# Moving the gate's part of the adaLN projection from block 0 to the last block

**Trace summary.** One profiled execution on the slowest core, in us unless ns is written; L12 is line 12 of the kernel. 1 busy time (PEld: TensorE's weight loads), 2 busy tenths in 40 slices (PEclk: granted clock), 3 DMA queues, 4 the chain that ended last, 5 costly groups with the idle time before them and its releaser, 6 DMA issues.

```text
span 939.1 us, 13346 instructions; the slowest of 8 cores (929.1 to 939.1 us)
## 1 busy us (share of the span) xinstructions
PE 874.3 (93%) x4888; PEld 738.8 (79%) x4888; DVE 614.3 (65%) x1164; ACT 390.5 (42%) x711; POOL 376.2 (40%) x211
## 2 busy tenths in 40 slices
PE   0378999999999999999999999999999999899995
PEld 0357877877877877877877898888888799899995
DVE  4876785558766768776666733774775764745744
ACT  2446744443433442433442443433524523535551
POOL 1653775412224412223310573361561551534672
PEclk9678999999999999999999999999999999999998
DMA  9889966599986798886745456365464469486461
GB/s 263 270 259 329 287 216 230 158 281 319 304 262 228 246 296 310 304 287 222 233 148 181 136 177 227 115 188 191 134 206 155 146 204 313 146 265 214 130 224 45
DMA packets 63376, 207.63 MB, mean 221 GB/s; under 512 B 6192, under 2 KB 15696, under 8 KB 61776
## 3 DMA queue, kind: packets, MB, share of 16 engines
q1 hardware_dynamic: 54944, 202.56, 66.4%
q10 hardware_dynamic: 8368, 4.23, 1.7%
HBM read 165.83 MB, written 40.93 MB: 220 GB/s over the span
## 4 chain that ended last, share of the span: by engine, by line
PE 82%; DVE 8%; DMA 5%; ACT 2%; issue 2%; POOL 1%; SPq 1%; DVEq 0%; ACTq 0%
PE ubank L634 21%; PE ubank L636 20%; PE ubank L635 20%; PE bank_o L703 5%; DMA w_raw<-w_tiles 4%; PE bank_x L689 3%; PE ubank L735 2%; PE ubank L733 2%; PE ubank L734 2%; PE bank_y L801 1%; DVE th L1346 1%; DMA xn<-x 1%; PE bank_y L604 1%; DVE conv L1474 1%; PE bank_o L796 1%
## 5 line engine op out<-in xcount | busy, mean ns | idle before, releaser
L634 PE MATMUL ubank<-h_hi,w_hi 128*128 128x512 f32 (+3 forms) x944 | 347.1, 368 | 1.8 <-DVE conv L1509 1.5
L636 PE MATMUL ubank<-h_hi,w_lo 128*128 128x512 f32 (+3 forms) x944 | 336.9, 357 | 0.0
L635 PE MATMUL ubank<-h_lo,w_hi 128*128 128x512 f32 (+3 forms) x944 | 336.1, 356 | 0.0
L1908 POOL TENSOR_TENSOR w_lo<-w_raw,w_hi 128x1024 fp32r<-128x1024 f32 x88 | 210.6, 2404 | 262.3 <-ACT w_hi L960 262.2
L634 PEld LDWEIGHTS ubank<-h_hi,w_hi 128*128 128x128 f32 x944 | 178.7, 189 | 28.6 <-issue 3.1
L635 PEld LDWEIGHTS ubank<-h_lo,w_hi 128*128 128x128 f32 x944 | 178.9, 189 | 25.9 <-issue 2.6
L636 PEld LDWEIGHTS ubank<-h_hi,w_lo 128*128 128x128 f32 x944 | 178.5, 189 | 26.2
L1474 DVE SCALAR_TENSOR_TENSOR conv<-ubank,prm,conv 128x509 f32<-128x509 f32 (+2 forms) x192 | 143.7, 749 | 38.2 <-ACT hist L1115 31.9
L1110 ACT ACTIVATE conv<-ubank,prm 128x512 f32<-128x512 f32 x64 | 49.8, 778 | 206.3 <-PE ubank L636 206.3
L1918 POOL TENSOR_TENSOR pre_lo<-pre_raw,pre_hi 128x1024 fp32r<-128x1024 f32 x18 | 43.3, 2407 | 148.6 <-ACT pre_hi L969 148.6
L960 ACT ACTIVATE w_hi<-w_raw 128x1024 fp32r<-128x1024 f32 x88 | 92.1, 1054 | 25.1 <-DMA w_raw<-w_tiles 16.1
(11 more groups left out here) (239 smaller groups left out, 1317.1 us busy)
## 6 DMA issues: line engine op xcount, KB each, us to landing
w_raw<-w_tiles SPq DMA_DIRECT2D x88, 512.0 KB, 3.9
w_hi<-w_parts SPq DMA_DIRECT2D x78, 512.0 KB, 5.9
w_lo<-w_parts SPq DMA_DIRECT2D x78, 512.0 KB, 7.1
ada_w<-w_ada SPq DMA_DIRECT2D x12, 1024.0 KB, 17.4
w_parts<-w_hi SPq DMA_DIRECT2D x20, 512.0 KB, 4.0
w_parts<-w_lo SPq DMA_DIRECT2D x20, 512.0 KB, 5.5
pre_raw<-w_tiles SPq DMA_DIRECT2D x18, 512.0 KB, 5.3
w_parts<-pre_hi SPq DMA_DIRECT2D x18, 512.0 KB, 8.5
```

Source lines behind the costliest of these rows:

```text
L634: pe.matmul(out_ap, a_hi, m_hi, start=first, stop=False)
L635: pe.matmul(out_ap, a_hi, m_lo, start=False, stop=False)
L636: return pe.matmul(out_ap, a_lo, m_hi, start=False, stop=last)
L1908: pool.tensor_tensor(w_lo[:, l % SLOTS, 0:n], w_raw[:, l % SLOTS, 0:n], w_hi[:, l % SLOTS, 0:n].bitcast(F32), ALU.subtract).then_inc(*lo_r ...
```

**Timings so far.**

| | before |
|---|---|
| time, median of 3 runs | 940.06 us (939.21 to 941.94) |
| time of the profiled execution | 940.87 us |
| its span (core 4, the slowest) | 939.1 us |
| spans of cores 0 to 7 | 930.2, 938.0, 938.8, 930.1, 939.1, 932.6, 929.1, 937.7 us |
| their mean granted clocks | 0.994, 0.979, 0.976, 0.994, 0.976, 0.996, 0.997, 0.977 |
| TensorE (PE) matmuls busy | 874.3 us, 93% |
| VectorE (DVE), ScalarE (ACT), GpSimd (POOL) busy | 65%, 42%, 40% |
| 16 DMA engines | 207.63 MB, mean 221 GB/s |

**Task.**

```python
shift, scale, gate = jnp.split(jax.nn.silu(c) @ w_ada + b_ada, 3, axis=-1)
h = standardize(x) * (1.0 + scale[:, None, :]) + shift[:, None, :]
q, k, v, g_attn, z, xbc, dt_raw, g_merge = split_columns(h @ w_in, IN_WIDTHS)
y_attn = sliding_window_sink_attention(q, k, v, sinks) * jax.nn.silu(g_attn)
y_ssd = mamba2_ssd_branch(z, xbc, dt_raw, ...)
g_a, g_s = jnp.split(jax.nn.sigmoid(g_merge + b_merge), N_BRANCHES, axis=-1)
mixed = g_a * (y_attn @ w_br_attn) + g_s * (y_ssd @ w_br_ssd)
out = mixed @ w_out
res = DEEPNORM_ALPHA * x + gate[:, None, :] * out
return standardize(res) * ln_g + ln_b
```

**Change tried.** The gate's chunks (numbers 4 and 5) are no longer loaded whole. Each of their 16 rows of 128 x 512 (256 KB) is loaded, scaled and added by itself, at the first four tiles of each group of the last block; the load is issued two places earlier in the weight queue. The first row of each chunk lands in `gate_part` and is its partial sum, the others go through a ring of four row buffers. The sums on TensorE stand behind the v unit, and VectorE adds the bias there. The mask and the rotary tables are loaded at load 8, not at load 3.

```diff
-GATE_ROWS = {1: range(0, 2), 2: range(2, 5), 3: range(5, 8), 4: range(8, 12), 5: range(12, 16)}
-GATE_SUMS = {2: range(0, 2), 3: range(2, 5), 4: range(5, 7), 5: range(7, 9), 6: range(9, 11), 7: range(11, 14)}
+GATE_AT = {6 * g + t: 4 * g + t for g in range(4) for t in range(4)}
+GATE_RING = 4
...
-ADA_ORDER = (0, 2, 1, 3, 4, 5)
+ADA_ORDER = (0, 2, 1, 3)
...
+            def load_gate_row(r):
+                n, k = divmod(r, KT)
+                j = r - 1 - n
+                if r == 0:
+                    for s in range(PRE_SLOTS):
+                        sp.wait_ge(*pre_stored[s].at(len(PRE)))
+                if j == 2:
+                    sp.wait_ge(*hlo_ready.at(KT * NB))
+                if k and j >= GATE_RING:
+                    sp.wait_ge(*gate_summed.at(j - GATE_RING + 1))
+                to, landed, _ = gate_slot(r)
+                sp.dma_start(to, w_ada[4 + n].rearrange("p (k n) -> p k n", n=T)[:, k, :]).then_inc(*landed.done())
...
             for l in range(1, NL):
                 store(l - STORE_LAG)
                 load(l)
-                if l == 3:
-
-                    sp.wait_ge(ada_sum, 3)
-                    sp.wait_ge(ada_summed, 3)
-                    for n in ADA_ORDER[4:6]:
-                        load_ada(n)
+                if l == 8:
+
                     sp.dma_start(maskb[:, :], kmask).then_inc(mask_landed, 16)
...
+                    if key[1] == LAST and 6 * key[2] + key[3] - 2 in GATE_AT:
+                        load_gate_row(GATE_AT[6 * key[2] + key[3] - 2])
...
-                    if b == 0 and p == 9:
-
-                        pe.wait_ge(*tok_ready.at(1))
-                        for a in (4, 5):
-                            pe.wait_ge(*gate_summed.at((KT - 1) * (a - 3)))
-                            ada_sums(bank_s, S_ADA + 4 * (a - 4), gate_part[:, a - 4, :])
...
             own_unit(("k",))
             own_unit(("v",))
+            pe.wait_ge(*y1_ready.at(OT * GROUPS))
+            pe.wait_ge(*gate_summed.at(2 * (KT - 1)))
+            for n in range(2):
+                ada_sums(bank_o, 4 * n, gate_part[:, n, :])
             finish(GROUPS - 1)
...
+            def gate_scaled(r):
+
+                row, landed, at = gate_slot(r)
+                act.wait_ge(*landed.at(at))
+                act.activation(row, row, ACT.Copy, scale=silu_c[:, r % KT:r % KT + 1]).then_inc(*scaled_ready.done())
...
-                    for r in GATE_ROWS.get(p, ()) if b == 0 else ():
-                        ada_scaled(4 + r // KT, r % KT)
+                    if b == LAST and p in GATE_AT:
+                        gate_scaled(GATE_AT[p])
...
+            dve.wait_ge(ada_summed, 6)
+            dve.tensor_tensor(ada[:, 16:24], bank_o[:, 0:8], par("b_ada", 16, 8), ALU.add).then_inc(*done_link())
+            after_link()
+            dve.tensor_scalar(ada[:, 16:24], ada[:, 16:24], 0.5, None, ALU.mult).then_inc(*done_link())
             dve.memset(kz[:, :, :], 0.0).then_inc(*done_link())
             after_link()
             rotate_low(0)
```

More of the change, by code:

```diff
@@ L264, in program @@
         state = place("state", [P, GROUPS, HG * HD])
-        gate_part = place("gate_part", [P, 2, T], at=o_state + 4 * K)
         o_a = base[0]
@@ L354, in program @@
         pre_lo = place("pre_lo", [P, PRE_SLOTS, KT * P], F32R, at=o_a + 16 * K)
+        o_pre = base[0]
         pre_hi = place("pre_hi", [P, PRE_SLOTS, KT * P], F32R)
@@ L357, in program @@
         ada_w = [place(f"ada_w{n}", [P, KT, T], at=a) for n, a in enumerate(
-            [o_a + 16 * K, o_h + 48 * K, o_h + 32 * K, o_a, o_h + 32 * K, o_h + 48 * K])]
+            [o_a + 16 * K, o_h + 48 * K, o_h + 32 * K, o_a])]
+        gate_part = place("gate_part", [P, 2, T], at=o_pre)
+        gate_row = [place(f"gate_row{n}", [P, 2, T], at=a) for n, a in enumerate([o_pre + 4 * K, o_a + 26 * K])]
         ubank = [ctx.enter_context(nc.psum_tensor(f"ubank{n}", [P, T], F32)) for n in range(UBANKS)]
@@ L362, in program @@
             ctx.enter_context(nc.psum_tensor(f"bank_{n}", [P, T], F32)) for n in "xsyo"]
-        S_DT, S_CS, S_DEC, S_ADA = NT * NH, (NT + OT) * NH, (NT + 2 * OT) * NH, 400
+        S_DT, S_CS, S_DEC = NT * NH, (NT + OT) * NH, (NT + 2 * OT) * NH
         cs_dram = nc.dram_tensor("cs_dram", [NH, OWN], F32, kind="Internal").ap()
@@ L427, in program @@
         pre_landed = [Signal(f"pre_landed{n}", 16) for n in range(PRE_SLOTS)]
+        part_landed = [Signal(f"part_landed{n}", 16) for n in range(2)]
+        row_landed = [Signal(f"row_landed{n}", 16) for n in range(GATE_RING)]
         pre_stored = [Signal(f"pre_stored{n}", 16) for n in range(PRE_SLOTS)]
@@ L469, in drained, with gate_slot @@
             return og_ready, key[1] + 1
+        def gate_slot(r):
+            n, k = divmod(r, KT)
+            if k == 0:
+                return gate_part[:, n, :], part_landed[n], 1
+            j = r - 1 - n
+            return gate_row[j % GATE_RING // 2][:, j % 2, :], row_landed[j % GATE_RING], j // GATE_RING + 1
         def width(l):
@@ L1322, in h_high @@
                 dve.wait_ge(*hf_ready.at(2 * (KT * b + k + 1)))
-                if b == 1 and k == 0:
-                    dve.wait_ge(*gate_summed.at(2 * (KT - 1)))
                 if b >= 2 and k == 0:
@@ L1677, in _ @@
                         take_dt(b)
[L1678 to L1684, removed]
                     if b < LAST:
@@ L1961, in gate_sum @@
             def gate_sum(r):
[L1963 to L1969, removed]
+                n, k = divmod(r, KT)
+                if k == 0:
+                    return
+                partial = gate_part[:, n, :]
+                pool.wait_ge(*scaled_ready.at(sum(map(len, ADA_ACT)) + r + 1))
+                pool.wait_ge(*gate_summed.at(r - 1 - n))
+                pool.tensor_tensor(partial, partial, gate_slot(r)[0], ALU.add).then_inc(*gate_summed.done())
             next_split(("dt", 0))
@@ L1977, in _ @@
                         pre_low(PRE_AT[TILE[key] - 1])
-                    for r in GATE_SUMS.get(p, ()) if b == 0 else ():
-                        gate_sum(r)
+                    if b == LAST and p in GATE_AT:
+                        gate_sum(GATE_AT[p])
                     if b < LAST and p == DT_AFTER:
```

**Effect.** New time over old: 1.009, so slower.

| | before | after |
|---|---|---|
| time, median of all executions | 940.23 us (7) | 951.21 us (7) |
| ratio to before | | 1.009, 95% interval 1.0068 to 1.0112 |
| profiled execution, time | 940.87 us | 945.59 us |
| its span, slowest core | 939.1 us | 943.8 us |
| its span, fastest core | 929.1 us | 936.2 us |

The change made the kernel 0.9% slower, where 0.6% faster was forecast. One of the seven executions after took 1048 us, with the four cores of one die at a granted clock of 0.82 to 0.84, and the ratios leave such executions out. The profiled execution after is one of its two shortest; four others took 950.6 to 951.6 us.

What follows compares the result with a forecast made beforehand. The prediction took TensorE, busy 93% of the span, to bound the kernel. Its terms summed as 940.1 - 6.4 + 1.3 - 0.3 = 934.7 us, with a range of 931.0 to 938.6 us.

Steps and rivals of the forecast that it cites:

- Without the 4 MB the slow cores look like the fast one: -6.4 us: Block 0, 15 us from 80 on: without the gate's loads, core 4's 3.0 us stall and 3.4 us of clock go.
- The sums cost 1.7 us where they leave and where they come: no net change: The gate's eight column sums on TensorE, 1.7 us, leave block 0 and come back behind the v unit.
- A new wait of 1.3 us for `rf_lo` behind v, 0.3 us of it given back: Before the first q unit TensorE waits 1.3 us for VectorE; the nearly full weight queue catches up perhaps 0.3 us.
- the unlikely case: Behind v, the new pause lets the clock fall as after block 0's stall, +3.4 us; slower by over 0.3%: chance 0.04.
- The scalings and additions fall into idle time: about 0: Last block: work on the gate's rows fits idle time of ScalarE and GpSimd, with DMA share near a half.
- The strongest way to the other side: 942 us: Clock falls behind v (+3.4 us), rows in the last block hold up weights (4 us); slower by over 0.3%: chance 0.04.

Runs made afterwards that it cites:

- another kernel with the same relief: The changed kernel with GpSimd's split of the fourth weight tile in block 0 held until after VectorE's scans; 956.94 us median, ratio 1.0111 to the kernel before.

**Why the prediction was wrong.**

It forecast 934.7 us against 940.1 before. The measured time is 951.2 us. The main cause is GpSimd's additions of the gate rows in the last block. Four of them stand beside VectorE operations that are held until GpSimd's is done (one on three columns took 1.98 us and not 0.14, and ended within 0.02 us of GpSimd's). VectorE becomes late, and TensorE stalls for 5.9 us between 500 and 760 us, where it had 1.5 us, with 1.6 us of clock on top (0.95 from 500 to 532 us on seven of eight cores: 0.05 of 32). With these four of the fourteen additions left out, and nothing else, the stalls were 1.5 us again and the ratio to before fell from 1.009 (1.0068 to 1.0112) to 1.0035 (1.0003 to 1.0066), the median from 951.2 to 946.1 us. Together with two other mends of order (VectorE's two gate operations later, and GpSimd's split of one weight tile in block 0 held until VectorE's scans are done) the kernel took 937.3 us, ratio 0.9952 (0.9928 to 0.9975). So 13.9 of the 16.5 us by which the forecast missed, by the medians, went with the order of VectorE's and GpSimd's work.

- **Without the 4 MB the slow cores look like the fast one: -6.4 us.** Right in direction in block 0, and too large. Core 4 began the same matmul of block 1 at 176.5 us and not at 184.4. Of these 7.9 us 1.8 are the sums that moved away, and 1.5 were there ahead of the late tile already (68.8 and 70.3 us at the first tiles), so 4.6 are relief. Two things that the forecast did not count took from it. The weight tile, no longer late, is split by GpSimd just while VectorE scans, the scans take 3.51 us and not 1.36, and all eight cores stall for 1.4 us. And the two cores of a neighbouring pair no longer run 7 to 8 us apart; most cores wait longer for their loads in the middle blocks, and some stall there (up to 2.2 us in the profile of the change, 7.0 us in that of another kernel with the same relief). With the 4 MB loaded again for nothing, the kernel took 947.9 us and no core stalled in the middle. So for this kernel as changed, no gain from the relief can be seen at the end; in the kernel of 937.3 us a part of it was left.
- **The sums cost 1.7 us where they leave and where they come: no net change.** Right: 1.84 us in both places.
- **A new wait of 1.3 us for `rf_lo` behind v, 0.3 us of it given back.** The wait was 1.4 us, as told. The pause let the weight queue catch up more than foretold: core 4 was 3.3 us behind at the first q unit and 1.6 us behind 36 us later. The clock drop behind it, which was kept for the unlikely case at 3.4 us, came at half that size: 0.96 from 760 to 800 us on core 4 and five others, which is 1.6 us. With the two gate operations of VectorE moved behind, the wait was gone and the median 1.2 us less, within the intervals.
- **The scalings and additions fall into idle time: about 0.** This is the step that failed. It held for ScalarE: without the scalings the kernel was no faster (ratio 1.0098). It failed for GpSimd, whose additions cost 4.4 us of TensorE's stalls and 1.6 us of clock, 5.1 us in the medians. The step took the idle time of the engine itself for proof, and asked nothing of whom its operations hold up. The rows needed were in the trace of before: at 326.6 us VectorE's edge operation took 1.30 us beside a GpSimd operation of 1.30 us, where it takes 0.14 alone, and in the last block it missed GpSimd's `w_lo` by 0.5 us.
- **The strongest way to the other side: 942 us** was a clock drop behind v and weights held up by the rows in the in-order queue. The first came, the second did not: no transfer ended one of the new waits in the last block. The time went past that 942 us by a way that was not named.

What is open: the profile of the change explains a time of 945.6 us, and four of its seven executions took 950.6 to 951.6 us. Stalls in the middle blocks of the size seen in other kernels with the same relief would fill that. With the old loads back they were gone, and eight of nine executions lay between 946.8 and 949.6 us. But no profile of such an execution of the changed kernel itself was taken, so the cause of these 5 us is not shown. From the attention to the end core 4 lost another 2.4 us: 1.0 in a longer wait for `mix_lo`, ahead of which ScalarE waited 2.52 us for a weight tile where it had waited 1.54, and 1.4 in a new wait for `ptb_lo` at 868 us. What lengthened these two was not followed.

**What to carry to other kernels.**

Before work is given to GpSimd because it is idle, look in the timeline at what VectorE does at that moment: here an addition of two SBUF tiles waited for the end of GpSimd's operation, and one on three columns came to cost 2 us. Place such work beside VectorE operations that read PSUM (none of these was held here), or away from the chain that frees TensorE's banks. A transfer that comes earlier also starts the work that hangs on it earlier; ask what that work will meet, and whether cores that ran apart will now ask for memory together.

**What the runs showed of the hardware.**

- Some VectorE operations without a PSUM operand were held until the GpSimd operation they met was done. Additions of two SBUF tiles ended within 0.02 us of it (521.49 and 521.48, 385.87 and 385.86 us), the tensor_scalar `dif` 0.09 us after it, a scan 0.3 us after it (76.91 and 76.64 us). Not all such operations were held: the statistics of a tile in SBUF (`stats<-xn`) took 0.69 us at 106.06 us, in the midst of a `w_lo` of 2.42 us. Those that read PSUM kept their times (0.68 us).
- A stall of TensorE of 2.0 us was followed by a clock of 0.95 from 500 to 532 us (a stretch at 1.2 GHz and the rest at 2.4) on seven of eight cores; the same stretch without the stall had 1.00 on all eight. Behind the stall of 1.4 us in block 0 seven cores had 1.00 from 80 to 95 us, and one 0.89. A drop came without such a stall too: core 0 of the kernel before had 0.91 from 480 to 500 us, with 19.74 of 20 us busy.
- In the kernel before, one core of each pair of neighbours was 7 to 8 us behind the other from block 0 on. With four megabytes less for both they were within 2 us of each other, and with the four megabytes back they were 4 to 8 us apart again.
